# VectorE's modulations as eight fused multiply-adds of 128x128, in place of one broadcast multiplication and three halving additions

### What is the reference?

```python
def adaln_pre_norm(x, c, g, w_mod, b_mod):
    mod = jax.nn.silu(c) @ w_mod + b_mod          # w_mod: 1024 x 3072 per layer
    shift, scale, gate = jnp.split(mod, 3, axis=-1)
    h = rms_norm(x, g, NORM_EPS) * (1.0 + scale[:, None, :]) + shift[:, None, :]
    return h, gate

def short_conv_mixer(h, w_in, conv_k, w_out):
    b_gate, c_gate, xin, z = jnp.split(h @ w_in, 4, axis=-1)
    t = c_gate * xin
    ...
    return (b_gate * conv * jax.nn.silu(z)) @ w_out
```

### What does the change do?

The multiplication of the whole block by a broadcast `silu(c)` and the three additions that halve the number of slices go. In their place slice 0 is multiplied by its scalar into `mod_acc`, and each of the seven other slices is multiplied by its scalar and added to `mod_acc` in one instruction. Each instruction waits for the one before it. The wait for the place in `mod_acc` stands now before the first instruction, and the weight block is only read. GpSimd's modulations stay as they are.

```diff
                 elif kind == "mod_v":
                     c, c_col, n, s, free = a
-                    block = mod_room(n)
-                    c_tiles = silu_c[:, c_col:c_col + KD].unsqueeze(2).to_broadcast([P, KD, P])
+                    block, total = mod_room(n), mod_acc[:, s, :]
                     q.wait_ge(*at(*mod_loaded(n)))
                     q.wait_ge(*at("silu"))
-                    e.tensor_tensor(block, block, c_tiles, ALU.mult).then_inc(*up("mod_tree_v", c, KD))
-                    q.wait_ge(*at("mod_tree_v", c, KD))
-                    for k in (4, 2):
-                        e.tensor_tensor(block[:, 0:k, :], block[:, 0:k, :], block[:, k:2 * k, :], ALU.add).then_inc(*up("mod_tree_v", c, k))
-                        q.wait_ge(*at("mod_tree_v", c, k))
                     if free:
                         q.wait_ge(*at(*free))
-                    e.tensor_tensor(mod_acc[:, s, :], block[:, 0, :], block[:, 1, :], ALU.add).then_inc(*up("mod_part_v", c))
+                    e.tensor_scalar(total, block[:, 0, :], silu_c[:, c_col:c_col + 1], None, ALU.mult).then_inc(*up("mod_chain_v", c, 0))
+                    for k in range(1, KD):
+                        q.wait_ge(*at("mod_chain_v", c, k - 1))
+                        e.scalar_tensor_tensor(out=total, in0=block[:, k, :], scalar=silu_c[:, c_col + k:c_col + k + 1], in1=total,
+                                               op0=ALU.mult, op1=ALU.add).then_inc(
+                            *(up("mod_chain_v", c, k) if k < KD - 1 else up("mod_part_v", c)))
```

### What did one profiled run look like?

How to read it: one execution, slowest core, us unless ns; L and a number is a source line. 1 busy time by engine, 2 the same in 40 slices (tenths; PEclk the granted TensorE clock), 3 DMA queues, 4 the chain that set the end, 5 groups by cost and what they waited for, 6 DMA issues and landing times.

```text
span 3508.7 us, 36717 instructions
## 1 busy us (share of the span) xinstructions
PE 3080.3 (88%) x14153; PEld 2449.3 (70%) x14153; DVE 1681.9 (48%) x3071; ACT 1284.4 (37%) x2356; POOL 1071.7 (31%) x730
## 2 busy tenths in 40 slices
PE   5999998888887879787878987899799899999998
PEld 5777776776666757676666755566577688888886
DVE  3543445446555464646454516899933321212224
ACT  2311114344444444444444435665342321212122
POOL 2332223433334243333432213322003332323231
PEclk7999999999999989898988998999899999999998
DMA  6232232311111111212112210000002111111111
GB/s 176 54 96 71 74 90 78 100 49 48 49 48 36 49 48 37 61 39 58 40 51 72 77 51 26 1 1 1 1 1 84 40 44 56 44 53 42 55 40 63
DMA packets 313320, 184.47 MB, mean 53 GB/s; under 512 B 9086, under 2 KB 308026, under 8 KB 312890
## 3 DMA queue, kind: packets, MB, share of 16 engines
q1 hardware_dynamic: 313146, 182.12, 18.2%
HBM read 169.50 MB, written 12.60 MB: 52 GB/s over the span
## 4 chain that ended last, share of the span: by engine, by line
PE 55%; DVE 22%; ACT 8%; issue 7%; POOL 4%; DMA 4%; SPq 0%; DVEq 0%; POOLq 0%; ACTq 0%
PE psum L1078 45%; DVE work_t L1605 3%; DVE top_t L1603 3%; DMA w_raw_t<-in_conv_w_in 2%; PE psum L1158 1%; DVE swp_t L1466 1%; DVE rot_t L1464 1%; ACT swp_t L1777 1%; ACT prob_t L1796 1%; PE psum L1282 1%; DMA w_raw_t<-in_dil_w_in 1%; PE psum L1182 1%; POOL w_lo_t L2007 1%; DVE qk_t L1471 1%; PE psum L1136 1%
## 5 line engine op out<-in xcount | busy, mean ns | idle before, releaser
L1078 PE MATMUL psum<-h_hi_t,w_hi_t 128*128 128x512 f32 x2576 | 1062.4, 412 | 82.9 <-ACT swp_t L1777 38.9
L1078 PE MATMUL psum<-h_hi_t,w_lo_t 128*128 128x512 f32 x2576 | 1024.4, 398 | 0.0
L1078 PE MATMUL psum<-h_lo_t,w_hi_t 128*128 128x512 f32 x2576 | 1024.0, 398 | 0.0
L2007 POOL TENSOR_TENSOR w_lo_t<-w_raw_t,w_hi_t 128x1024 fp32r<-128x1024 f32 (+4 forms) x221 | 477.1, 2159 | 1710.7 <-ACT w_hi_t L1691 1710.7
L1078 PEld LDWEIGHTS psum<-h_hi_t,w_hi_t 128*128 128x128 f32 x2576 | 498.3, 193 | 204.6 <-ACT swp_t L1777 43.0
L1078 PEld LDWEIGHTS psum<-h_hi_t,w_lo_t 128*128 128x128 f32 x2576 | 495.4, 192 | 108.4
L1078 PEld LDWEIGHTS psum<-h_lo_t,w_hi_t 128*128 128x128 f32 x2576 | 498.2, 193 | 102.1 <-issue 4.7
L1691 ACT ACTIVATE w_hi_t<-w_raw_t 128x1024 fp32r<-128x1024 f32 (+4 forms) x221 | 209.0, 946 | 511.5 <-DMA w_raw_t<-in_conv_w_in 243.8
L1415 DVE SCALAR_TENSOR_TENSOR x_t<-psum,mod_t,x_t 128x512 f32<-128x512 f32 x128 | 95.9, 750 | 304.0 <-PE psum L1078 303.9
L1776 ACT ACTIVATE swp_t<-psum 64x512 f32<-64x512 f32 x96 | 57.1, 595 | 376.7 <-DVE rot_t L1464 376.6
L1603 DVE MAX8 top_t<-work_t 128x8 f32<-128x384 f32 (+5 forms) x192 | 171.2, 892 | 3.3
(11 more groups left out here) (220 smaller groups left out, 4588.4 us busy)
## 6 DMA issues: line engine op xcount, KB each, us to landing
w_raw_t<-in_dil_w_in SPq DMA_DIRECT2D x64, 512.0 KB, 4.4
w_raw_t<-in_ada_w SPq DMA_DIRECT2D x48, 512.0 KB, 5.7
w_raw_t<-in_f_w_in SPq DMA_DIRECT2D x44, 512.0 KB, 3.8
w_raw_t<-in_conv_w_in SPq DMA_DIRECT2D x32, 512.0 KB, 4.5
w_raw_t<-in_w_mod SPq DMA_DIRECT2D x32, 512.0 KB, 5.6
w_own_t<-in_w_mod SPq DMA_DIRECT2D x16, 512.0 KB, 7.5
x_park<-x_t SPq DMA_DIRECT2D x2, 4096.0 KB, 12.6
x_t<-x_park SPq DMA_DIRECT2D x16, 512.0 KB, 3.8
```

The source lines that it names most:

```text
L1078: done = e.matmul(bank_of(room), wp[:, s, k, :], ap[:, k, half_of(h)], start=(k == 0 and i == 0), stop=(k == kt - 1 and i == 2))
L2007: e.tensor_tensor(w_lo[:, s, 0:kt, :], w_raw[:, n % RAW, 0:kt, :], w_hi[:, s, 0:kt, :].bitcast(F32), ALU.subtract).then_inc(*up("w_lo", n))
```

### How long did it take before?

| | |
|---|---|
| time, median of three runs | 3509.47 us (3505.56 to 3513.21) |
| profiled execution, its own time | 3510.52 us |
| profiled execution, span | 3508.7 us |
| TensorE busy (matmul) | 3080.3 us, 88% of the span |
| VectorE busy | 1681.9 us, 48% |
| ScalarE busy | 1284.4 us, 37% |
| GpSimd busy | 1071.7 us, 31% |
| 110 to 540 us: TensorE waits for `w_lo` of GpSimd | 12.4 us in 13 waits |
| 110 to 540 us: TensorE waits for `mod_acc` of VectorE | 14.1 us in 3 waits |

### What was expected?

TensorE's matmuls, together with VectorE's modulations, were taken to bound the convolution stage. Modulations there (3 to 5 us, less hidden backlog) and setup (up to 1 us) summed to +3.5 us: 3513 us, 3504 to 3522 in 8 cases of 10.

### Did it help?

The kernel needs nearly the same time, 0.18% more.

The changed kernel takes 3517.42 us (median of 18 runs, 3512.52 to 3522.28) against 3511.39 us for the kernel before (median of 18 runs). The ratio is 1.0018, with a 95% interval of 1.0010 to 1.0025: 3.5 to 8.8 us slower, some 6 us by the medians. One run of the kernel before (4089.96 us) was disturbed; it is among the 18 of the median, but not in the ratio.

The account below looks back on a forecast made before the run.

Parts of the forecast that it names:

- The most likely class of the forecast: Whole kernel: time within 0.2% of the kernel before, chance 0.64; slower by over 0.2% had 0.26, faster 0.10.
- The length of the new form: One undisturbed VectorE modulation: eight chained instructions take 2.98 us, 0.25 us longer than the old form's 2.73.
- The wait beside GpSimd: VectorE modulations beside GpSimd's subtractions: the wait of about 2 us stays unchanged, as the chain meets the same two instructions.
- The way to the other side: VectorE beside GpSimd: short fused instructions remove the 2 us wait from some eight modulations, ending near 3500 us; no separate chance.
- the number of modulations that count: Convolution stage: 11 to 19 of the 32 VectorE modulations lie on the path, costing 3 to 5 us at 0.25 each.
- what TensorE's own backlog hides: Convolution stage: an unsized deduction from the 3 to 5 us, since TensorE waits only 12.4 + 14.1 us there.
- The setup: Setup, before the convolution stage: its one modulation on the path adds up to 1 us.

### Why was the prediction right, and what it mis-sized?

The forecast was 3513 us, from a sum of +3.5 us on a kernel of 3509.47 us. Measured were 3517.42 us and +6 (3.5 to 8.8 by the interval); the rest of the 4.4 us between forecast and time is the kernel before, which took 3511.39 us this time. The most likely class of the forecast, within 0.2%, came true at 0.18%.

**The cause of the slowdown is the longer VectorE modulation, and this is shown.** A modulation that ends later frees its weight buffer later, and TensorE waited 6.9 us longer for weights whose low part came later. In the convolution stage one modulation takes 3.60 us in place of 3.33 (busy time and gaps of 32, divided by 32). The old form, padded to 3.59 us with one further instruction, lost at least as much (ratio 1.0026, 1.0016 to 1.0036; the change itself 1.0018, 1.0010 to 1.0025). The new form, cut to seven instructions and 3.11 us, was slightly faster than the kernel before (0.9991, 0.9982 to 1.0000). So the length explains the loss, and neither the form of the eight instructions nor the wait that was moved ahead of them is needed for it.

**The length of the new form** was forecast as 2.98 us undisturbed and measured as 2.99. The estimate came from the fused multiply-add at two sizes (1.284 us at 1024 columns, 0.751 at 512), so 1.04 ns a column and 0.22 us to start. The one of 512 has an input in PSUM, the memory that TensorE writes, which the new form has not; that this made no difference was not known then. At 128 columns it gives 0.35 us, and 0.35 us was measured, which with the 1.284 gives the same 1.04 ns and 0.22 us. The scalar multiplication took 0.28 us and not 0.25, and the gaps a little under 0.04; the two errors cancel. The chain handles 1024 columns in place of 1920 but pays the start eight times and the gap of 0.04 us seven times. The Trainium skill says the same of the cause, in "VectorE: DVE Perf Modes", section "The TRN2 errata": a fixed latency is exposed between instructions and is paid by each small tile. The trace agrees so far that 0.22 of 0.35 us doesn't shrink with the columns.

**The wait beside GpSimd was carried over unchanged**, and that held. The excess of the mean over the undisturbed length is 0.60 us before (3.33 less 2.73) and 0.61 after (3.60 less 2.99). The chain of waits of the changed kernel, 240 to 260 us, shows where it sits now (start us, length us):

```profile
244.28 0.20 DVE mod_acc_t L1331
...
244.51 1.27 DVE mod_acc_t L1334
...
245.81 1.28 DVE mod_acc_t L1334
...
247.11 0.36 DVE mod_acc_t L1334
...
249.04 4.56 DMA w_raw_t<-in_conv_w_in
...
253.63 1.07 ACT w_hi_t L1690
...
254.77 2.37 POOL w_lo_t L2006
...
257.27 2.78 PE psum L1078 x11
```

The lines from 247.11 us on are the path of the loss: the modulation ends, the next weights are loaded into its buffer, split by ScalarE and GpSimd, and then multiplied.

Two of the eight instructions of the modulation are 0.91 us longer than the others (1.27 and 1.28 in place of 0.36). GpSimd's two subtractions for `y_lo` run beside them, from 244.32 to 246.93 us, and the second of the two instructions ends 0.16 us after them. In the kernel before, the same place has a multiplication of 2.19 us in place of 1.14 and an addition of 1.68 in place of 0.70, two waits of about 1 us. The Trainium skill states in "SBUF — State Buffer", section "SBUF: two separate sides", that where a VectorE instruction with two inputs in SBUF meets a GpSimd instruction that reads SBUF, the one that starts first has the shared pair of ports for the whole instruction, and the other is blocked. The trace agrees: both long instructions have two inputs in SBUF, and the end of the second follows that of the subtraction. The way to the other side that the prediction named (short fused instructions that pass GpSimd without a wait, 3500 us) did not occur.

**The step that was mis-sized** is the number of modulations that count, a term of the sum: "On the path that makes 11 to 19 times 0.25 us, 3 to 5 us, less what TensorE's own backlog hides". The sum was +3.5 us, and +6 was measured, with 3.5 at the edge of the interval. The count came from the share of the chain of waits, divided by the length of one modulation, and as a count of the chain it was right: 15 modulations stand on it in the kernel before, 14 of them behind the products for `xin` and `b`. But the chain is not the whole of what counts, and then a deduction was made for the backlog. With 2.1 us of needless VectorE instructions put into 16 of the modulations of the kernel before, those behind the products for `xin` and `b`, 44 us were lost for 33.5 of padding, an estimated 15 of it by the lower clock of TensorE; so these 16 count almost wholly, and there was next to nothing to deduct. With the same padding in the 16 others, 14 us were lost, an estimated 8 by the clock; so these, of which the chain of waits has one, count in part. At 0.27 us that is 16 x 0.27 = 4.3 us and about 0.2 x 4.3 = 0.9 for the others: 5.2 us, against 6 by the medians. The two halves need not add up. With one further instruction of 0.26 us in every modulation 7.8 us were lost (5.6 to 12.6 by the interval), as if 22 or more of them counted; the change itself, 6 us at 0.27 each, makes some 22 (13 to 33). Both middles lie above the 11 to 19, of which a deduction was still made.

**The setup** was given up to 1 us for its one modulation on the path, and no run shows that term. The changed kernel reaches the stage 0.4 us later (119.24 against 118.87 us), but the two kernels with padding in the stage alone, whose setup is that of the kernel before, reach it at 119.37 and 116.25 us.

What stays open: the single traces differ by 6.9 us, some 1.7 us more than the sum above. One load on the chain took 5.88 us after where its counterpart took 4.59; whether this comes with the change was not tried. The effect of the moved wait alone was not tried either; the run with seven instructions has it and loses nothing.

### What carries over to other kernels?

Before a few wide instructions are turned into many narrow ones, count starts as well as columns: on VectorE here a start was worth 0.16 us for a plain instruction with two tensors (0.29 us at 128 columns, 1.22 at 1024), 0.22 for a fused one, and a dependent gap 0.04, so that fewer columns in all (1024 against 1920) still took 0.26 us more. An engine that is busy for under half of the span can set the end through a buffer that it frees: find that chain, multiply the difference by the number of its links, and deduct nothing for the other engine's backlog unless a row shows it. Where two paths are nearly tied, the share in the chain of waits is a poor count of the links. A padding put into one half of the places, and then into the other, tells which of them count; a small one in all of them tells how many. Keep it small: here 2.1 us a place also cost clock.

### What did the runs show of the hardware?

GpSimd gained and nobody used it. Its subtractions for `y_lo`, 110 to 545 us, before:

```profile
L2032 POOL TENSOR_TENSOR y_lo_t<-yv_t,y_hi_t 128x512 fp32r<-128x512 f32 x16 | 28.1, 1774 | 5.2 <-ACT y_hi_t L1753 5.2
```

and after:

```profile
L2031 POOL TENSOR_TENSOR y_lo_t<-yv_t,y_hi_t 128x512 fp32r<-128x512 f32 x16 | 20.8, 1315 | 4.8 <-ACT y_hi_t L1752 4.8
```

A subtraction that met VectorE's wide multiplication was longer by up to the rest of it; one that meets an instruction of 0.35 us is hardly longer. That took 7.3 us off GpSimd in the stage, but VectorE's own wait stayed, since it still meets the same two instructions, and TensorE had no wait for `y_lo` in either kernel.

An instruction with a single tensor input was held off too. The scalar multiplication of 128x128 took 0.28 us as a rule, but in the setup it ran beside GpSimd's subtraction of 1024 columns (timeline of the changed kernel, 70.9 to 74 us):

```profile
70.50 2.78 POOL L2006 TENSOR_TENSOR w_lo_t<-w_raw_t,w_hi_t 128x1024 fp32r<-128x1024 f32 x1
...
71.08 2.29 DVE L1331 TENSOR_SCALAR mod_acc_t<-w_own_t,silu_c_t 128x128 f32<-128x128 f32 x1
```

It ended at 73.37, shortly after GpSimd's instruction at 73.28.

The third finding is the price of TensorE's clock. With 33.5 us of padding behind `xin` and `b` TensorE waited 36.6 us for `w_lo` in place of 12.4, and 48 us of the stage in place of 17 were at the lower level, so that 44 us were lost. Which waits bring the clock down was not tried: the longest wait for `w_lo` was 2.8 us both in the changed kernel, with 14 us at the lower level, and in the kernel padded behind `c` and `z`, with 34.
